# Attention scores of a float32 decoder trunk: the two components' score matmuls issued in turn, behind one wait

**Trace summary.** How to read it: one execution, slowest core, us unless ns; L and a number is a source line. 1 busy time by engine, 2 the same in 40 slices (tenths; PEclk the granted TensorE clock), 3 DMA queues, 4 the chain that set the end, 5 groups by cost and what they waited for, 6 DMA issues and landing times. The chain is left out here.

```text
span 2600.9 us, 33368 instructions
## 1 busy us (share of the span) xinstructions
PE 2267.0 (87%) x12006; PEld 1334.8 (51%) x12007; DVE 678.5 (26%) x1248; ACT 530.2 (20%) x953; POOL 342.7 (13%) x659
## 2 busy tenths in 40 slices
PE   7999998988879929899989996899955999999992
PEld 3444445555545515566656663444533666666661
DVE  3222105766744320000000011442340010010013
ACT  3111003444431002122222221102001222222220
POOL 0000000000000032122222221000013222222220
PEclk9999997777979859999999998899977999999996
DMA  4000101000000169997999622500046878988996
GB/s 139 33 33 32 49 0 65 1 1 0 0 3 33 41 265 420 420 411 288 372 415 408 257 80 98 205 0 19 33 171 263 328 298 348 371 363 372 390 423 247
DMA packets 86108, 500.23 MB, mean 192 GB/s; under 512 B 25884, under 2 KB 28452, under 8 KB 51248
## 3 DMA queue, kind: packets, MB, share of 16 engines
q1 hardware_dynamic: 68720, 465.75, 44.1%
q0 software_dynamic: 17344, 33.88, 3.5%
HBM read 479.09 MB, written 40.14 MB: 200 GB/s over the span
## 5 line engine op out<-in xcount | busy, mean ns | idle before, releaser
L733 PE MATMUL psum<-arena 128*64 128x256 f32 x6272 | 705.7, 383 | 17.8 <-DMA arena<-in_w_up 15.5
L733 PEld LDWEIGHTS psum<-arena 128*64 128x64 f32 x6272 | 539.1, 138 | 207.4 <-issue 74.5
L759 PE MATMUL psum<-arena 128*64 128x512 f32 x1568 | 358.1, 597 | 51.0 <-issue 51.0
L548 PE MATMUL psum<-const,arena 128*128 128x128 f32 x1332 | 242.5, 311 | 173.9 <-DMA arena<-normed,gather_now 78.0
L1230 DVE TENSOR_TENSOR arena<-arena,psum 128x256 f32<-128x256 f32 x98 | 41.3, 422 | 1092.9 <-PE psum L733 1092.9
L548 PEld LDWEIGHTS psum<-const,arena 128*128 128x128 f32 x1332 | 174.6, 163 | 273.8 <-issue 188.2
L759 PEld LDWEIGHTS psum<-arena 128*64 128x64 f32 x1568 | 123.9, 136 | 217.5 <-issue 217.5
L583 PE MATMUL psum<-arena 128*128 128x512 f32 x512 | 230.8, 606 | 1.2 <-DVEq L295 1.2
L681 PE MATMUL psum<-arena 128*128 128x512 f32 x512 | 223.5, 595 | 0.7 <-ACT arena L926 0.7
L622 PE MATMUL psum<-arena 64*128 64x512 f32 (+3 forms) x384 | 165.8, 658 | 11.5 <-ACT arena L854 10.3
L583 PEld LDWEIGHTS psum<-arena 128*128 128x128 f32 x512 | 97.7, 195 | 115.1 <-issue 115.1
(11 more groups left out here) (134 smaller groups left out, 1353.8 us busy)
## 6 DMA issues: line engine op xcount, KB each, us to landing
arena<-in_w_gate SPq DMA_DIRECT2D x64, 2048.0 KB, 10.2
arena<-in_w_up SPq DMA_DIRECT2D x64, 2048.0 KB, 10.9
arena<-in_w_down SPq DMA_DIRECT2D x64, 2048.0 KB, 10.6
arena<-expert_out SPq DMA_DIRECT2D x16, 1024.0 KB, 9.7
arena<-in_w_qkv SPq DMA_DIRECT2D x6, 2048.0 KB, 7.9
normed<-arena SPq DMA_DIRECT2D x16, 512.0 KB, 2.6
arena<-in_x SPq DMA_DIRECT2D x4, 1024.0 KB, 8.6
arena<-in_w_o SPq DMA_DIRECT2D x1, 4096.0 KB, 12.8
```

Source lines behind the costliest of these rows:

```text
L548: last = nc.tensor.transpose(psum[:, BANK * dst_bank + P * k:BANK * dst_bank + P * (k + 1)], src(k), ident)
L733: last = nc.tensor.matmul(psum[T * h:T * (h + 1), BANK * at:BANK * at + HF], xT[:, k % 4, T * (k // 4):T * (k // 4 + 1)], w[:, k, HF * h:H ...
L759: last = nc.tensor.matmul(psum[T * h:T * (h + 1), BANK * DOWN:BANK * (DOWN + 1)], hiddenT[:, f % 2, T * (f // 2):T * (f // 2 + 1)], wd[:, ...
```

**Old kernel.**

| | before |
|---|---|
| time, median of 3 runs | 2602.94 us (2602.8 to 2607.1) |
| profiled execution, its own time | 2602.8 us |
| its span | 2600.9 us |
| granted TensorE clock, whole span | 0.922 |
| TensorE matmul busy (PE) | 2267.0 us, 87% |
| VectorE busy (DVE) | 678.5 us, 26% |
| ScalarE busy (ACT) | 530.2 us, 20% |
| attention, 410 to 740 us: PE, DVE, ACT busy | 295.16, 231.72, 136.21 us of 330 |
| attention, 410 to 740 us: granted clock | 0.80 |
| all score matmuls (L622), busy | 165.8 us |

**Computes.**

```python
def one_block(args):                      # one block of 128 queries
    qi, bi = args
    q_pos = bi * Q_BLOCK + jnp.arange(Q_BLOCK)
    dist = q_pos[:, None] - k_pos[None, :]
    bias = rel_bias.astype(jnp.float32)[rel_bucket(dist)].transpose(2, 0, 1)
    logits = jnp.einsum('bqhcd,bkhcd->bhcqk', qi, k).astype(jnp.float32) + bias[None, :, None]
    logits = jnp.where((dist >= 0)[None, None, None], logits, -jnp.inf)
    p = jax.nn.softmax(logits, axis=-1)
    a = p[:, :, 0] - lam * p[:, :, 1]     # c = 0 and c = 1: the two components
    return jnp.einsum('bhqk,bkhe->bqhe', a.astype(v.dtype), v)
```

**Change tried.** The scores of both components of a step now begin behind both waits: the exponentials of component 0 and of component 1 of the step before must be done before the first score matmul. The order of the matmuls changes as well: the loop over column pieces is outside, the loop over components inside. For qb from 4 to 7, where a component has two pieces, the order was (c0, piece 0), (c0, piece 1), (c1, piece 0), (c1, piece 1) and is now (c0, piece 0), (c1, piece 0), (c0, piece 1), (c1, piece 1). For qb from 0 to 3 there is one piece and the order is as before. The matmuls, their operands and their banks are unchanged, and each component still raises its own `scores[c]` with its last matmul.

```diff
                 st = 16 * hp + 8 * s + qb
                 if qb == 0:
                     pe.wait_ge(staged[s], 2 * hp + 2)
-                for c in range(2):
-                    if not first_use:
+                if not first_use:
+                    for c in range(2):
                         pe.wait_ge(exped[c], st)
-                    width = P * (qb + 1)
-                    for w0 in range(0, width, BANK):
-                        w = min(BANK, width - w0)
+                width = P * (qb + 1)
+                for w0 in range(0, width, BANK):
+                    w = min(BANK, width - w0)
+                    for c in range(2):
                         last = nc.tensor.matmul(psum[:, BANK * score_bank[c] + w0:BANK * score_bank[c] + w0 + w],
                                                 q_head[s][HD * c:HD * (c + 1), P * qb:P * (qb + 1)],
                                                 k_head[s][HD * c:HD * (c + 1), w0:w0 + w], start=True, stop=True)
-                    last.then_inc(scores[c], 1)
+                        if w0 + w == width:
+                            last.then_inc(scores[c], 1)
```

**Outcome.** Slower: a run takes 3.2% more time than it did.

| | before | after |
|---|---|---|
| time, median | 2604.44 us (2602.8 to 2607.1, 4 runs) | 2688.18 us (2687.33 to 2691.99, 4 runs) |
| ratio to before | | 1.0323 (95% interval 1.0305 to 1.0341) |
| span of the profiled execution | 2600.9 us | 2690.1 us |
| score matmuls, first to last start | 399.3 to 735.8 us | 400.3 to 821.3 us |
| granted TensorE clock, whole span | 0.922 | 0.904 |

The kernel is 84 us slower. The score matmuls stretch over 421.0 us instead of 336.5 us, 84.5 us more, of 89.2 us between the two profiled executions. The loss is thus in the attention, but for some 5 us, as much as the changed kernel's own four runs differ by.

The account below looks back on a forecast made before the run. The prediction took a ring of component preparations, combination, exponential and scores to bound each attention step once the lead is lost. 67 - 25 + 13, about 55 us of loss, gave 2658 us, range 2628 to 2700 us.

Parts of the forecast that it names:

- gross loss of 67 us: Attention steps: lead of component 0's scores lost to the one wait, about 1.05 us a step, 8.4 us a head.
- The lead is lost, and a ring of three engines sets the step.: Attention step, qb = 6: component 0's scores start 1.66 us later; preparations, combination, exponential and scores become one ring.
- The size of the ring's loss, 67 - 25 = 42 us.: Whole attention: 67 us for the lost lead, of which slack where TensorE is clocked down takes back some 25 us.
- Where TensorE is clocked down it is the limit, and there the ring has slack.: Attention heads slower than the one read: TensorE limits there, which takes back some 25 us of the loss.
- The overlap of the two components, counted as half.: Score matmuls: components run partly side by side, so half of the 26 us for the piece order counts, 13 us.
- The order of the pieces.: Scores without overlap: component 0's second piece waits behind component 1's first, about 0.8 us in half the steps, 26 us.
- The strongest way to a faster kernel.: Attention: components side by side halve 166 us of score matmuls, TensorE stays the limit, about 2570 us; faster at 0.06.

**Why the prediction was right: slower, with one term too large and one missing.**

The forecast was 2658 us, slower, from a gross loss of 67 us, less 25 us, plus 13 us. Measured: 2688.18 us, 84 us more. The direction and the mechanism held, but the sum comes out 29 us short: one of its terms was too large, and the largest single cost beside the lost lead was not in it. That the time lies within the range of 2628 to 2700 us owes to the width of the range, as no term stood for that cost.

**The lead is lost, and a ring of three engines sets the step.** This step held. Before, component 0's scores were computed while VectorE and ScalarE still worked at component 1 of the step before, and in the head that the forecast was read from VectorE could take them, for qb = 6, 0.29 us after that exponential had ended. After the change it is 3.59 us. The wait is the main cause of the outcome: with the one wait alone, and the pieces in the old order, the kernel took 2688.29 us against 2596.53 us, the whole loss.

**The size of the ring's loss, 67 - 25 = 42 us.** This held for a ring at full clock. It was measured by adding to the changed kernel, in the two places of a step in which TensorE pauses, matmuls of 384 columns whose result nobody reads. The attention then ran at a granted clock of 0.94, and the score matmuls were spread over 377.0 us, 40.5 us more than before (336.5 us). For qb = 6 VectorE got component 0 2.01 us after the exponential, 1.72 us later than before, where the forecast had 1.66 us. Both parts of the 42 us show in single heads, the eight steps from one head's first score to the next head's: a head of this kernel took 47.6 us, which is 9.1 us more than a fast head of the kernel before (38.5 us, clock 0.91; the forecast had 8.4 us a head) and 0.6 us more than a slow one (47.0 us, clock 0.71).

**"Where TensorE is clocked down it is the limit, and there the ring has slack."** This is where the forecast came out too low. It took the low clock as a matter of the old kernel alone: beside an old head at a clock of 0.71, a ring at full clock is hardly longer, but the ring did not run at full clock. On the ring the scores are a link like any other, so each one that runs at 1.2 GHz makes the step longer by its own stretch: 1.77 us for qb = 6 at full clock, 3.35 us at half. A head of the changed kernel took 53.8 us at a clock of 0.71, longer than even the slow heads before. And the change itself brings the clock down, from 0.80 to 0.71 over the attention. Added work in TensorE's pauses gave it back in doses:

| | score matmuls spread over | granted clock, attention |
|---|---|---|
| before | 336.5 us | 0.80 |
| changed kernel | 421.0 us | 0.71 |
| with 384 columns added, on half of the array's rows | 399.5 us | 0.85 |
| with 256 columns added, on all rows | 394.1 us | 0.87 |
| with 384 columns added, on all rows | 377.0 us | 0.94 |

Of the 84.5 us, 44.0 us (421.0 - 377.0) thus go with the clock and 40.5 us with the ring at nearly full clock. The split is by this one run, whose added work may itself cost a little and whose clock was not yet 1.00.

**The overlap of the two components, counted as half.** This term (13 us for the missing half) was too large. At full clock, in the run with 384 columns added, the scores of both components, 896 columns for each, took 1.77 us together, and VectorE had component 0 at 1.77 us after the start; in the kernel before component 0 alone, with the same 896 columns, took 1.81 us to reach VectorE (599.77 to 601.58). The two run fully side by side. The forecast had compared 1.9 ns a column for qb = 6 with 1.4 ns for qb = 1, but its 3.43 us for qb = 6 held component 1's wait until 1.66 us after the start, and so said little of the overlap. The Trainium skill, "TensorE: Matmul & The Clock Gate", section "Part 3: Packing small matmuls — row/col tiling", says that matmuls in distinct row groups run at the same time; this trace agrees, with 1.77 against 1.81 us.

**The order of the pieces.** The forecast saw its danger in component 0's second piece behind component 1's first. Since the two components run side by side, that costs nothing once both may start: the two orders behind one wait took 1.0323 (new order, 1.0305 to 1.0341) and 1.0350 (old order, 1.0324 to 1.0375) times the time of the kernel before. With each component behind its own wait and the pieces in the new order, the kernel did lose, 2635.75 against 2596.53 us: the second piece then stands behind component 1's wait, and at full clock VectorE got component 0 of qb = 7 1.32 us after the exponential instead of 0.37 us. Part of this loss may be the clock's, 0.76 against 0.80 in the attention.

**The strongest way to a faster kernel.** It said that side by side the scores halve, TensorE stays the limit, and some 2570 us come out; the 33 us of that gain are not worked out from the 166 us of score matmuls, half of which would be 83 us. The scores did come to run side by side, but TensorE was no longer the limit: ahead of the scores of every step from qb = 4 to 7 it stood idle for at least 1.07 us, and most of these scores ran at half the clock.

What sets the clock here is only partly known. The Trainium skill, "TensorE: Matmul & The Clock Gate", section "Part 1: The HAM clock gate (the "warmup" mystery)", says that the clock follows how busy TensorE has been of late. The runs agree that filling its pauses raises the clock, from 0.71 to 0.94. But its busy share is not enough to read it from: the kernel before had TensorE busy for 295.16 of 330 us, 89%, and was granted 0.80, while the changed kernel with the added matmuls of 384 columns was busy for 268.26 of 378 us, 71%, and was granted 0.94. Busy time is itself longer at the low clock, and added matmuls on half of the array's rows raised the clock less than the same ones on all rows (0.85 against 0.94).

**What to carry to other kernels.**

A wait that is brought forward to cover two buffers costs the lead of the first buffer's work, even where the engine that waits is the busiest one: look at when that work starts in the trace and what runs beside it, add up the ring that remains, and compare that with the present step. Work that moves onto the ring also brings its clock with it, so take the ring's TensorE links at both clock levels. Overlap that a merged wait brings is worth nothing to the time if what it brings forward, here component 1's scores, is not what the step waits for.

**What was not expected of the hardware.**

- Two float32 matmul streams on different 64-row halves of the array ran side by side in full: 2 x 896 columns in 1.77 us, where one stream of 896 columns took 1.81 us to its reader.
- The granted clock of the attention rose from 0.71 to 0.94 when matmuls of 384 columns whose result nobody reads were put into TensorE's pauses, and the kernel took 2650.68 us with the added matmuls against 2688.18 us without (ratios to the kernel before 1.0187 and 1.0323). The same number of added columns on half of the rows reached 0.85 and 2672.33 us.
